# Two landing slots instead of three for the later modulation weights of a two-block transformer kernel

### Which function is being tuned?

```python
c_act = jax.nn.silu(c)                        # c is (1, 2048)
for l in range(DEPTH):                        # DEPTH = 2
    mod = c_act @ w_mod[l] + b_mod[l]         # w_mod is (2, 2048, 6144)
    shift, scale, gate = jnp.split(mod, 3, axis=-1)
    h = rmsnorm(x, norm_gain[l]) * (1.0 + scale[:, None, :]) + shift[:, None, :]
    proj = h @ w_in[l]                        # 2048 x 7504
    ...                                       # sparse attention, retention
    x = x + gate[:, None, :] * (y @ w_out[l])
```

### Which lines change?

The third landing slot of pieces 64 and later, in columns 1536 to 2559 of the buffer `SY`, is no longer used, and its semaphore is gone. The pieces alternate between the two slots in `P`. GpSimd starts a run of pieces with two fetches instead of three and then fetches two pieces ahead of the one consumed in the same step. Pieces 160 and 161 have no slot wait of their own; piece 160 is still held until the second layer's input is turned, as before.

```diff
--- before.py
+++ after.py
@@ -357,7 +357,7 @@
         for name in ("pe_piece", "pe_turned", "pe_bias", "pe_side",
                      "act_hi", "act_stored", "act_x", "act_y", "act_h", "act_side",
                      "dve_lo", "dve_stored", "dve_x", "dve_y", "dve_h", "dve_side",
-                     *[f"mod_in{i}" for i in range(11)], "const_in", "pos_in", "x_in", "meta_in", "forget_in", "ffn_in", "decay_in", "turned_in", "out_done",
+                     *[f"mod_in{i}" for i in range(10)], "const_in", "pos_in", "x_in", "meta_in", "forget_in", "ffn_in", "decay_in", "turned_in", "out_done",
                      *[f"ring_in{i}" for i in range(NS)], *[f"expert_in{i}" for i in range(NG)]):
             handles[name] = sem(name)
         marks = Marks(handles)
@@ -388,8 +388,7 @@
              I["peer_w_query_2"][0]]
         gb = TAB[:, 0:2048]
         PM = U[0:16, 0:4104]
-        mod_in = [*[late[:, 1024 * b:1024 * b + 1024] for b in range(8)], P[:, 0, GA:GA + 1024], P[:, 1, GA:GA + 1024],
-                  SY[:, 1536:2560]]
+        mod_in = [*[late[:, 1024 * b:1024 * b + 1024] for b in range(8)], P[:, 0, GA:GA + 1024], P[:, 1, GA:GA + 1024]]
         bf, bf_s = sm[:, 72:80], sm[:, 80:88]
         stk, stk2 = S[:, 0:128], S[:, 128:256]
         posr, posc = S[:, 1256:1512].bitcast(I32), S[:, 1512:1514].bitcast(I32)
@@ -453,7 +452,7 @@
 
             if m < 64:
                 return m % 8, m - 8 if m >= 8 else None
-            return 8 + m % 3, m - 3 if m >= 67 else None
+            return 8 + m % 2, m - 2 if m >= 66 and m not in (160, 161) else None
 
 
 
@@ -2180,10 +2179,9 @@
                 if b0:
                     mod_load(first)
                     mod_load(first + 1)
-                    mod_load(first + 2)
                 for m in range(first, last):
-                    if b0 and m + 3 < last:
-                        mod_load(m + 3)
+                    if b0 and m + 2 < last:
+                        mod_load(m + 2)
                     yield
 
             def meta_sum(p, n):
```

### Where does the old version spend its time?

How to read it: one execution, slowest core, us unless ns; L and a number is a source line. 1 busy time by engine, 2 the same in 40 slices (tenths; PEclk the granted TensorE clock), 3 DMA queues, 4 the chain that set the end, 5 groups by cost and what they waited for, 6 DMA issues and landing times.

```text
span 3274.6 us, 30806 instructions
## 1 busy us (share of the span) xinstructions
PE 2162.6 (66%) x12338; PEld 1494.6 (46%) x12338; DVE 1707.8 (52%) x2690; ACT 873.1 (27%) x1310; POOL 792.4 (24%) x680
## 2 busy tenths in 40 slices
PE   4799999989999889979988884133222222233235
PEld 2576777778788767656657784000000000000001
DVE  2336556554656654332344568655655556565530
ACT  1233444434454443454544431000000000000000
POOL 1011100000000000000000015555555555555552
PEclk8999999989999989999989997566666666666667
DMA  8798865547755444432423659899999999999998
GB/s 315 292 311 275 292 199 165 167 161 245 221 166 166 139 130 146 129 109 71 129 86 105 204 199 376 343 425 425 425 425 425 425 425 424 425 425 425 425 423 341
DMA packets 243562, 901.00 MB, mean 275 GB/s; under 512 B 20358, under 2 KB 45196, under 8 KB 176972
## 3 DMA queue, kind: packets, MB, share of 16 engines
q0 software_dynamic: 94208, 612.85, 46.2%
q1 hardware_dynamic: 148768, 285.58, 27.0%
q10 hardware_dynamic: 444, 0.61, 0.1%
HBM read 894.77 MB, written 2.10 MB: 274 GB/s over the span
## 4 chain that ended last, share of the span: by engine, by line
PE 55%; DMA 30%; DVE 8%; ACT 4%; issue 2%; POOL 1%; SPq 0%; DVEq 0%; ACTq 0%; POOLq 0%
PE pp L1640 47%; DMA late<-in_peer_v,MI 9%; PE tp L1640 6%; DMA P<-in_peer_v,MI 5%; DMA ring<-in_peer_v,MI 5%; DMA x<-in_peer_v,MI 4%; DMA SY<-in_peer_v,MI 2%; DVE wL L1007 2%; PE tp L1643 2%; DMA late<-in_w_mod 1%; DMA ring<-in_w_in 1%; ACT wH L527 1%; DMA ring<-in_peer_w_query 1%; DMA x<-in_x 0%; DMA SY<-in_w_mod 0%
## 5 line engine op out<-in xcount | busy, mean ns | idle before, releaser
L1007 DVE TENSOR_TENSOR wL<-ring,wH 128x1024 fp32r<-128x1024 f32 (+3 forms) x504 | 581.6, 1161 | 643.7 <-ACT wH L527 642.4
L1640 PE MATMUL pp<-wH,hH 128*128 128x512 f32 (+3 forms) x1888 | 750.4, 397 | 40.8 <-issue 17.4
L1640 PE MATMUL pp<-wL,hH 128*128 128x512 f32 (+3 forms) x1888 | 720.7, 382 | 0.0
L1640 PE MATMUL pp<-wH,hL 128*128 128x512 f32 (+3 forms) x1888 | 720.0, 381 | 0.0
L527 ACT ACTIVATE wH<-ring 128x1024 fp32r<-128x1024 f32 (+3 forms) x504 | 503.7, 1005 | 512.4 <-PE pp L1640 351.8
L1640 PEld LDWEIGHTS pp<-wH,hH 128*128 128x128 f32 x1888 | 362.2, 192 | 177.2 <-issue 84.5
L1640 PE MATMUL pp<-late,S 128*32 128x512 f32 x736 | 225.0, 868 | 291.4 <-DMA SY<-in_peer_v,MI 74.8
L1640 PEld LDWEIGHTS pp<-wH,hL 128*128 128x128 f32 x1888 | 361.4, 191 | 63.5
L1640 PEld LDWEIGHTS pp<-wL,hH 128*128 128x128 f32 x1888 | 362.7, 192 | 55.7 <-issue 1.0
L1640 PE MATMUL pp<-P,S 128*32 128x512 f32 x376 | 264.0, 869 | 149.3 <-DMA x<-in_peer_v,MI 74.7
L1640 PE MATMUL pp<-x,S 128*32 128x512 f32 x376 | 165.8, 876 | 223.9 <-DMA ring<-in_peer_v,MI 223.9
(11 more groups left out here) (300 smaller groups left out, 2916.1 us busy)
## 6 DMA issues: line engine op xcount, KB each, us to landing
ring<-in_w_in SPq DMA_DIRECT2D x288, 512.0 KB, 4.3
ring<-in_w_out SPq DMA_DIRECT2D x96, 512.0 KB, 4.5
P<-in_w_mod POOLq DMA_DIRECT2D x85, 512.0 KB, 5.1
late<-in_w_mod SPq DMA_DIRECT2D x64, 512.0 KB, 9.2
SY<-in_w_mod POOLq DMA_DIRECT2D x43, 512.0 KB, 5.1
ring<-in_w_in SPq DMA_DIRECT2D x48, 368.0 KB, 4.5
ring<-in_peer_w_query SPq DMA_DIRECT2D x32, 512.0 KB, 4.4
ring<-in_w_in SPq DMA_DIRECT2D x24, 344.0 KB, 3.2
```

The costliest lines, as they stand in the source:

```text
L1007: tt(lo, raw, hi.bitcast(F32), ALU.subtract).then_inc(*tick("dve_lo", *names))
L1640: return e.matmul(o, l, r, start=start, stop=stop, skip_group_check=skip)
```

### What were the times without the change?

| | before |
|---|---|
| time, median of 3 runs | 3282.11 us (3276.46 to 3287.76) |
| the profiled execution | 3276.46 us, span 3274.6 us |
| PE busy | 2162.6 us (66%) |
| DVE busy | 1707.8 us (52%) |
| ACT busy | 873.1 us (27%) |
| POOL busy | 792.4 us (24%) |
| chain that ended last | PE 55%, DMA 30%, DVE 8%, ACT 4% |
| mean granted TensorE clock | 0.832 of full speed |

### What was expected?

TensorE was taken to bound the first in-projection. Losses of 10 us (368-wide groups), 4 us (256-wide group) and 8 us (two steps together among wide pieces) sum to 22, taken as 16: 3298 us, range 3285 to 3314.

### Did it help?

The edit cost 0.82% of the run time.

| | before | after |
|---|---|---|
| time, median of 6 runs | 3282.32 us (3276.46 to 3287.76) | 3308.27 us (3304.45 to 3314.61) |
| ratio after / before | | 1.0082 (95% interval 1.0065 to 1.0099) |
| the profiled execution, span | 3274.6 us | 3314.3 us |
| PE busy | 2162.6 us | 2189.4 us |
| DVE / ACT / POOL busy | 1707.8 / 873.1 / 792.4 us | 1707.7 / 873.0 / 795.1 us |

The kernel became 26 us slower (3308.27 - 3282.32). The two profiled executions lie further apart, 39.7 us, as that of before was the fastest of the six (3276.46 us) and that of after the slowest on record (3316.14 us). VectorE and ScalarE do the same work in the same time; in the stretch that the change touches, the difference lies in TensorE's waits and, for a smaller part, in its clock.

A forecast was written before the change was run, and what follows sets the result against it.

The forecast's parts named there:

- The direction, and that little is absorbed: Whole kernel: slower, chance 0.70; everything later hangs on the first in-projection, so little of the loss is absorbed.
- The first weight groups (pieces of 368 columns): Start of the first in-projection: steps average 2.5 us against 3.1 allowed; about 18 lose up to 0.6 each, 10 us.
- Pairs among the pieces of 512 columns: Wide pieces, first in-projection: where two steps fall together, the gap is some 1 us short; about 8 places, 8 us.
- The group of 256 columns: First in-projection, behind the 368-wide groups: tighter still, as it already waits before the change; 4 us.
- The discount from 22 to 16 us: Whole sum: 22 us cut to 16, since a stalled TensorE asks for weight pieces more slowly and landings should shorten.
- The way to the other side: First in-projection: landings fall from 5.2 to 4.0 us, a slot turns in 5.0, time stays near 3284; same 0.25.

### Why was the prediction right in size and wrong in where the time goes?

- **Main cause: shown.** TensorE consumes the modulation pieces one per step between weight pieces, mostly one step behind each weight piece, at some places two (a pair). With two slots a fetch is issued only after the piece two before it has been consumed, and at a pair, or where the weight pieces are short (256 columns), its landing ends after TensorE is ready. TensorE's waits for these fetches rose from 6.4 to 36.5 us, and at the end of the first in-projection the fetches were issued 30.1 us later (called lateness below). A kernel that kept all three slots and only issued one step later took 3310.9 us, as slow as the change (3308.3 us). With consumptions spread evenly, one per weight piece, two slots cost 5.3 us against three (3288.6 and 3283.2 us) instead of 26.

- **The direction, and that little is absorbed: right in the main.** The prediction gave 3298 us in a range of 3285 to 3314 and said slower; the kernel measured 3308.3. The stretch is bound by TensorE and everything later hangs on it: 30.2 us of lateness just behind it, 31.9 us at the end of the first block, and 26 us between the medians of whole runs (3282.3 and 3308.3).

- **The first weight groups (pieces of 368 columns): the step that failed.** The prediction averaged: a slot turns in 6.2 us (0.97 us from the start of a consumption to the next issue and a landing of 5.2 us), two slots allow a step per 3.1 us, the steps come every 2.5 us on average, so 18 steps lose up to 0.6 us each, 10 us. The ordinary steps lost nothing; the lateness stays at 3.21 us from one to the next. Two ordinary steps span 5.54 us, which leaves 5.54 - 0.97 = 4.6 us for a landing, and the seven fetches issued between 153 and 172 us landed in 4.1 us in the median, 4.4 at most, not in the 5.2 us of the sum. What was lost, 5.7 us, was lost at the two pairs there, up to 1.7 us of it by TensorE's lower clock. The margin is thin: with consumptions spread evenly, ordinary steps of these groups lost 2.1 us. A mean over even and paired steps is not what a buffer meets.

- **Pairs among the pieces of 512 columns: mis-sized.** The prediction took 5.2 us between the step before a pair and the pair's second step, 1 us short at each of 8 places, 8 us. The second step follows after about half a microsecond (two steps take 1.07 us in the kernel before), so with 3.51 us for an ordinary step the span is 4.0 us. The median landing is then too long by 4.7 + 0.97 - 4.0 = 1.7 us. From the first step of a pair to the step behind it the span is just as short, which the prediction did not count. Measured: six such places cost 1.7 to 3.3 us each, 15.2 us together, and a seventh nothing.

- **The group of 256 columns: mis-sized.** 4 us were put on it, and it cost 8.6. Stretches of 8 us there, the kernel before and then the kernel after (columns: stretch, length, busy time of PE, PEld, DVE, ACT, POOL, then TensorE's granted clock, DMA share, GB/s):

```profile
201.00:209.00 8.00, 7.06 (x65) 5.28 (x65) 2.56 (x3) 3.07 (x4) 1.59 (x3) 1.00 1.03 395
```

```profile
193.00:201.00 8.00, 4.68 (x39) 3.28 (x37) 1.85 (x3) 2.10 (x4) 1.50 (x3) 1.00 0.85 274
201.00:209.00 8.00, 6.71 (x50) 4.83 (x51) 0.69 (x1) 1.26 (x2) 1.06 (x2) 0.79 0.60 175
209.00:217.00 8.00, 4.54 (x40) 3.11 (x39) 2.08 (x3) 1.26 (x2) 1.06 (x2) 0.94 1.00 358
217.00:225.00 8.00, 7.33 (x56) 5.78 (x52) 2.92 (x3) 3.10 (x5) 1.58 (x3) 0.85 0.79 259
```

In the kernel before the DMA engines were busy throughout (share 1.03, 395 GB/s). In the kernel after they were not (0.85, 0.60 and 1.00 of three neighbouring stretches), with TensorE waiting for fetches in each. That fits a slot's round trip as the bound, but no run separates it from the load on the DMA engines. The clock below 1.00 in the last three rows is up to (0.21 + 0.06 + 0.15) x 8 = 3.4 us of the 8.6. With one step per weight piece, and so without pairs, the group still lost 6.1 us against three slots.

- **The discount from 22 to 16 us: wrong.** It was taken because landings should shorten. They did, from 5.2 to 4.7 us, but the terms above were too small by more than that: 10, 4 and 8 us stand against 5.7, 8.6 and 15.2 us. That the total came near, by one term too large and two too small, is luck in part.

- **The way to the other side:** it had landings falling to 4.0 us, and the first groups and the pairs then fitting. In the first groups this came true between the pairs (4.1 us, no loss); the pairs did not fit. With half of each fetch left out, even landings of 3.4 us in the median did not quite fit (3288.1 us, 18.7 us of waits).

- **The length of a landing.** In the kernel with two slots the landings took 4.7 us in the median for 512 KB, and 3.4 us with 256 KB, 3.8 and 2.9 us at least. The Trainium skill, "DMA: Bandwidth & Descriptors" (section "Anatomy of one DMA — SWDGE (gpsimd) path"), gives a transfer issued by GpSimd about 2.0 us fixed plus its bytes at 436 GB/s; by that an estimate for 512 KB is 3.2 us and for 256 KB 2.6 us, and the traces lie above it.

- **Left open:** how much of the 30 us is TensorE's lower clock after a stall; the granted clock bounds it at 6.7 us (worked out in the last section). No run kept the stalls and held the clock up.

### What carries over to other kernels?

Size the number of slots by the shortest span, not by the mean rate: with two slots, the issue delay plus the landing under load has to fit into the shortest time that two consecutive consumptions take. Here, among the 512-wide pieces, 5.7 us (0.97 of delay and 4.7 of landing) had to fit into 7.0 us at even steps, which it did, and into 4.0 us at pairs, which it did not. So, before a slot is taken away, either the consumption is spread evenly (two slots then cost 5 us here) or the slot is kept for the bursts; and in a stretch bound by TensorE most of a stall goes to the end (26 us between the medians here, for 30 us of lateness in the stretch).

### What did the runs show of the hardware?

Some stalls cost more than their wait: TensorE's granted clock fell after them. Four neighbouring stretches of the kernel after (columns: stretch, length, busy time of PE, PEld, DVE, ACT, POOL, then the granted clock, DMA share, GB/s):

```profile
300.00:304.00 4.00, 4.00 (x27) 2.49 (x29) 2.36 (x5) 1.97 (x2) 0.53 (x1) 1.00 0.75 217
304.00:308.00 4.00, 2.15 (x22) 1.12 (x19) 2.10 (x3) 1.33 (x2) 0.59 (x2) 1.00 0.69 211
308.00:312.00 4.00, 4.00 (x13) 3.09 (x12) 0.00 (x0) 0.00 (x0) 0.47 (x1) 0.57 0.91 363
312.00:316.00 4.00, 4.00 (x24) 2.84 (x23) 0.97 (x2) 1.97 (x2) 0.53 (x1) 1.00 0.02 3
```

TensorE was busy for 2.15 of 4 us, with waits of 0.50 us for ScalarE and 1.35 us for a fetch among the gaps, and in the next 4 us the granted clock was 0.57, so for most of them at 1.2 GHz instead of 2.4; 13 matmul records stand there in place of 24 to 27. In the timeline of PE the same form of matmul takes 0.39 us before and 0.63 us in that stretch:

```profile
307.88 0.39 PE L1639 MATMUL pp<-wL,hH 128*128 128x512 f32 x1
...
308.88 0.63 PE L1639 MATMUL pp<-wL,hH 128*128 128x512 f32 x1
```

In stretches of 8 us the clock is below 1.00 five times in the kernel after (0.79, 0.79, 0.94, 0.85 and 0.79), which is (0.21 + 0.21 + 0.06 + 0.15 + 0.21) x 8 = 6.7 us of clock, at most that much of the 30 us, and half of it in and just behind the 256-wide group; in the kernel before it is 1.00 over the whole in-projection (137 to 490 us). Not each stall did this: the step at 275.30 us came after a wait of 1.39 us, that at 346.52 us after one of 2.22 us, and the clock stayed at 1.00 in the 8 us around each and in the 8 us behind, although TensorE was busy for only 1.78 of the 4 us from 344 us. "TensorE: Matmul & The Clock Gate" of the Trainium skill (section "HAM oscillation — how this bites in real kernels") describes a kernel whose matmuls run throttled after each wait for a DMA. The first place here looks alike (0.57 after the wait); at the other two a wait alone did not bring the clock down.
